# The memory's norm in a hybrid encoder layer: squares beside the last head but one, root and scaling beside the last head

## The chip, the cores and the metric

The kernel runs on the 8 cores of one Trainium2 chip. Each core has TensorE (matrix products), VectorE, ScalarE, GpSimd, SyncE (which here only issues transfers) and 16 DMA engines. The metric is the device time in microseconds of the slowest core.

## What is computed

One layer of a streaming encoder on 512 tokens of width 2048, in float32. What matters here:

```python
h = rms_norm(x, ln_mix);   x = x + hybrid_mixer(h, ...)          # 4 groups of 4 heads, then w_mix_out
h = rms_norm(x, ln_cross); m = rms_norm(mem, ln_mem)             # mem: 256 x 2048
x = x + cross_attention(h, m, w_cross_q, w_cross_kv, w_cross_o)
h = rms_norm(x, ln_mlp);   x = x + squared_relu_mlp(h, w_mlp_up, w_mlp_down)
return rms_norm(x, ln_final)

def rms_norm(x, gain):
    return x * rsqrt(mean(x * x, axis=-1) + 1e-6) * gain
```

The change concerns the factor `rsqrt(mean(mem * mem) + eps)` of the 256 memory tokens.

## The kernel before

Each core owns 64 of the 512 tokens and computes alone; nothing is exchanged. It gets the tokens up to its own (zeros ahead of them). The first part computes the input projection for all its tokens in slabs of 128 columns ("narrow" slabs, 16 x 3 products each, lines 610 to 612) and of its own tokens ("own" slabs), and beside the slabs the 16 heads of the mixer. The heads are generators (`delta`, `retention`, `gla`, `stick`), one for each engine, which a fixed plan steps beside the slabs: the last four are the stick-breaking heads `stick(0)` to `stick(3)`. `stick(2)`, the last head but one, runs beside the last narrow slab; `stick(3)` runs after it, between the first mixing slabs.

The second part multiplies the rows of every further weight matrix as they come ("wide" slabs, 128 x 2048, 1 MB each): 16 of `w_mix_out` (MIX, the mixing slabs), 16 of `w_cross_q`, 16 of the keys, 16 of the values, 16 of `w_cross_o`, 64 up and 64 down of the MLP. The order on each engine is the order in which the code is written; there is no scheduler. SyncE fetches slab g into buffer g % 13 of `ring_raw` as soon as slab g-13 is used. ScalarE rounds it into `ring_hi` (3 buffers; `wide_hi`, line 1391), VectorE takes the rest, raw minus high, into `ring` (`wide_lo`, line 1993), and TensorE multiplies both (lines 1004 and 1007). Slabs 0 to 3 are split within `stick(3)`.

The memory: ScalarE issues its load into `mem_n` (line 1508) two slabs ahead of the end of the first part, and right behind it that of the core's own x (line 1509). In mixing slab 5 `memory_norm` on ScalarE squares the two tiles of 128 tokens with a sum (line 1432) into the scratch `z`, and takes logarithm and exponential of the sums (lines 1150 and 1151); `memory_norm` on VectorE scales both tiles in place (line 2053). From slab 6 on `turn_memory` on TensorE transposes eight pieces (line 1040), which `memory_hi` (line 1438) and `memory_lo` (line 2058) split, one beside each of slabs 8 to 15.

A stick-breaking head on ScalarE: scores in (line 1367), values, absolute value, exponential and logarithm (lines 1370 to 1372), exponential `sb_x` (line 1377), which TensorE's products `mix_ps<-sb_x,vtok` (line 682) wait for, then `norm` (lines 1162, 1150, 1151). On VectorE it ends with `y_own` (line 1592).

Of the kernel before, what the change touches and what calls it, by code (L numbers as in the profile page):

```python
# [10 lines left out]
ACT = mybir.ActivationFunctionType  # L11
AX = mybir.AxisListType

P = 128
# [114 lines left out]
def build(nc, x_cols, mem, positions, w_first, gla_w_up, dn_a_log, dn_dt_bias, w_mix_out, w_cross_q, w_key_t, w_value,  # L129
          w_cross_o, w_small, vec_cols, conv_cols, w_mlp_up, w_mlp_down, inv_freq, out):  # L130

    D, S = x_cols.shape
    NMEM = mem.shape[0]
    KT, NT, MT = D // P, S // P, NMEM // P
    DFF = w_mlp_up.shape[1]
    GW = D // 4
    NH = GW // P
# [67 lines left out]
    MIX, QUERY, KEY = 0, 1, 2  # L205
# [13 lines left out]
    DEAD_AT, PARTS_AT, RET_AT, TOP_AT = 158208, 174592, 186400, 210976  # L219
# [32 lines left out]
    with ExitStack() as ctx:  # L252
# [3 lines left out]
        on = {name: ctx.enter_context(nc.semaphore(name)) for name in SEMS}  # L256
# [20 lines left out]
        def at(offset, name, shape, dt=F32):  # L277

            with ExitStack() as parts:
                if offset:  # L280
                    alloc(parts)(f"under_{name}", [P, offset // 4])
                return alloc(parts)(name, shape, dt)
# [7 lines left out]
        z = at(32768, "z", [P, 4, S])  # L290
        st = at(KV_AT, "st", [P, KT, 2, T], F32R)
        mem_n = at(RET_AT + 8192, "mem_n", [P, MT, D])
# [1 line left out]
        x_g = at(PARTS_AT + 4096, "x_g", [P, KT, T])  # L294
        key_st = at(PARTS_AT, "key_st", [P, KT, 2, T], F32R)
        rst = at(PARTS_AT + 8192, "rst", [P, T])
        mem_c = at(PARTS_AT + 8448, "mem_c", [P, 2, MT])
        s_cols = at(PARTS_AT + 8480, "s_cols", [T, 4, NH])
        q_cols = at(PARTS_AT + 8544, "q_cols", [T, 3])
        x_t = at(TOP_AT, "x_own", [P, KT, T])  # L300
# [828 lines left out]
        def _(act):  # L1129
            chain = Chain(act, on["act_chain"])  # L1130
            fn = nc.scalar.activation
# [17 lines left out]
            def rsqrt(dst, src, scale):  # L1149
                chain.link(fn(dst, src, ACT.Ln, scale=scale, bias=eps_col[:]))  # L1150
                return fn(dst, dst, ACT.Exp, scale=-0.5)
# [211 lines left out]
            def stick(hd):  # L1363
                head = H_SB + hd
                head_starts(head)
                act.wait_ge(on["sb_scores"], hd + 1)
                fn(sb_x[:], M[3][:, 0:NT * T], ACT.Copy, scale=QSCALE).then_inc(on["sb_x"], 1)
                values(head)
                act.wait_ge(on["sb_masked"], hd + 1)
                chain.link(fn(sb_l[:], sb_x[:], ACT.Abs))  # L1370
                chain.link(fn(sb_l[:], sb_l[:], ACT.Exp, scale=-1.0))
                fn(sb_l[:], sb_l[:], ACT.Ln, bias=1.0).then_inc(on["sb_l"], 1)
                if hd == NH - 1:
                    act.wait_ge(on["slab_mul"], SLABS)
                    wide_hi(2)
                act.wait_ge(on["sb_z"], hd + 1)
                fn(sb_x[:], sb_x[:], ACT.Exp).then_inc(on["sb_w"], 1)
                if hd == NH - 1:
                    wide_hi(3)
                norm(head)  # L1380
                yield SEG
# [43 lines left out]
                act.wait_ge(on["x_added"], 4 + b + 1)  # L1425
                fn(x_sq[:, block_tiles(b)], x_t[:, block_tiles(b)], ACT.Square).then_inc(on["x_squared"], 1)

            def memory_norm():
                act.wait_ge(on["mem_in"], 16)
                scratch = z[:].rearrange("p b s -> p (b s)")  # L1430
                for mt in range(MT):
                    chain.link(fn(scratch, mem_n[:, mt], ACT.Square, accum_out=mem_c[:, 0, mt:mt + 1]))
                rsqrt(mem_c[:, 1], mem_c[:, 0], 1.0 / D).then_inc(on["mem_rstd"], 1)

            def memory_hi(j):
                act.wait_ge(on["mem_turned"], j + 1)
# [82 lines left out]
            for e in range(len(SIZE)):  # L1519
                for i in range(SIZE[e]):  # L1520
                    g = FIRST[e] + i
                    late = e - 1 in LATE_FOLD
                    if e and not late and e != VALUE and i == 0:

                        copy_products(e - 1)
                    if KEY < e < VALUE and i == 2:
                        copy_products(e - 1)
                    if e == DOWN:
                        for b in range(3):
                            if i == block_done(b) + 2:  # L1530
                                tail_copy(b)
                    if g > IN_TAIL and not (e == VALUE and 2 <= i <= HI + 1):
                        wide_hi(g)
                    if e == DOWN:
                        for b in range(2):
                            if i == block_done(b) + 4:
                                tail_square(b)
                    if KEY + 1 < e <= VALUE and i == 1:
                        score_low(e - 2)
                    if KEY < e < VALUE and i == 3:  # L1540
                        if e > KEY + 1:
                            score_exp(e - KEY - 2)
                        key_hi(e - 1)
                    if e == VALUE and i == 1:
                        attend_memory()
                    if e and not late and e != VALUE and i == 0:
                        finish(e - 1)
                    if e > UP and i == 1:
                        copy_products(e - 1)
                    if e > UP and i == 2:  # L1550
                        finish(e - 1)
                    if e in (QUERY, UP) and i == 5:
                        token_rstd((QUERY, UP).index(e))
                    if e == MIX and i == 5:
                        memory_norm()
                    if e == MIX and 8 <= i < 16:
                        memory_hi(i - 8)
            tail_square(2)
# [6 lines left out]
        def _(dve):  # L1565
# [405 lines left out]
            def stick(hd):  # L1971
                yield HOP
                dve.wait_ge(on["sb_masked"], hd + 1)
                chain.link(ts(sb_m[:], sb_x[:], -1.0, 0.0, ALU.mult, ALU.min))
                if hd == NH - 1:
                    wide_lo(1)
                dve.wait_ge(on["sb_l"], hd + 1)
                tt(sb_m[:], sb_m[:], sb_l[:], ALU.subtract).then_inc(on["sb_keep"], 1)
                if hd == NH - 1:
                    wide_lo(2)  # L1980
                dve.wait_ge(on["sb_cum"], hd + 1)
                tt(sb_x[:], sb_x[:], M[4][:, 0:NT * T], ALU.add).then_inc(on["sb_z"], 1)
                if hd == NH - 1:
                    wide_lo(3)
                y_out(Y_SB + hd, H_SB + hd)
                yield SEG


            def wide_lo(g):

                dve.wait_ge(on["wide_hi"], g + 1)
                if g < FIRST[DOWN + 1] - 1:
                    tt(ring[g % RING][:], ring_raw[g % RING][:], f32(ring_hi[g % HI][:]), ALU.subtract).then_inc(  # L1993
                        on["wide_lo"], 1)
                    return
                for h, at in enumerate((slice(0, D // 2), slice(D // 2, D))):
                    dve.wait_ge(on["wide_hi"], g + 1 + h)
                    tt(ring[g % RING][:, at], ring_raw[g % RING][:, at], f32(ring_hi[g % HI][:, at]), ALU.subtract).then_inc(
                        on["wide_lo"], 1)
# [50 lines left out]
            def memory_norm():  # L2050
                dve.wait_ge(on["mem_rstd"], 1)
                for mt in range(MT):
                    ts(mem_n[:, mt], mem_n[:, mt], mem_c[:, 1, mt:mt + 1], None, ALU.mult).then_inc(on["mem_normed"], 1)
# [104 lines left out]
            for e in range(len(SIZE)):  # L2158
                for i in range(SIZE[e]):
                    g = FIRST[e] + i  # L2160
                    if e and e - 1 not in LATE_FOLD and e != VALUE and i == 0:
                        finish(e - 1)
                    if KEY + 1 < e < VALUE and i == 1:
                        score_in(e - 2)
                    if e == VALUE and i == 1:
                        attend_memory()
                    if KEY < e < VALUE and i == 3:
                        key_lo(e - 1)
                    if g > IN_TAIL and not (e == VALUE and 1 <= i <= HI + 1):
                        wide_lo(g)  # L2170
                    if KEY + 1 < e < VALUE and i == 3:
                        weigh(e - KEY - 2)
                    if e == QUERY and i == 7:
                        query_scales()
                    if e > UP and i == 2:
                        finish(e - 1)
                    if e == MIX and i == 5:
                        memory_norm()
                    if e == MIX and 8 <= i < 16:
                        memory_lo(i - 8)  # L2180
                    if e == DOWN:
                        for b in range(3):
                            if i == block_done(b) + 3:
                                tail_add(b)
                        for b in range(2):
                            if i == block_done(b) + 5:
                                tail_sum(b)
# [66 lines left out]
```

## Time and profile before

| | us |
|---|---|
| median of three runs | 1245.63 (1243.72 to 1273.89) |
| the profiled execution's own time | 1243.23 |
| its span on the slowest core, core 5 | 1241.5 |
| its spans on the other cores | 1232.8 to 1239.6 |
| busy: TensorE, VectorE, ScalarE | 1113.8, 811.0, 638.1 |

Times of rows are microseconds from the first instruction of the core they belong to. The cores' first instructions don't lie on one another, so the same step stands at other times on another core. "x2" behind an operation is how many of it one row merges; in square brackets stands how long the engine was idle before it, and what it waited for. A share of busy time is a mean over stages with different limits, so the stages have to be read apart.

### The profile page before, as it was taken

Reading aid. Unit: us, or ns where it says so; the run is one execution under the profiler, and the core shown is the slowest. Engines: PE = TensorE matmul, PEld = TensorE weight load, DVE = VectorE, ACT = ScalarE, POOL = GpSimd, SP = SyncE. Lnnn points to the kernel's source line nnn. Section 1 sums busy time; section 2 is a strip of 40 time slices with the busy share of each in tenths; the row PEclk is TensorE's granted clock in tenths of the full one; section 3 lists DMA queues with packets and bytes.
Section 4 is the critical chain, followed back from the end, with each engine's and each line's share of the span. In section 5 each row is a group of like instructions: output and inputs, shape, how many; then the busy total and the mean of one; then the engine's idle time right before and its main releaser. Section 6 shows DMA issues by size and latency. Waiting matters only on the chain.

```text
span 1241.5 us, 15672 instructions; the slowest of 8 cores (1232.8 to 1241.5 us)
## 1 busy us (share of the span) xinstructions
PE 1113.8 (90%) x6574; PEld 880.6 (71%) x6574; DVE 811.0 (65%) x853; ACT 638.1 (51%) x657; POOL 39.1 (3%) x118
## 2 busy tenths in 40 slices
PE   5899999999999999999879899998998787867776
PEld 3788788888888888888656788676666555544444
DVE  4685546364533354423788775897998787777777
ACT  5532222223112332234777875786877666666665
POOL 6000000000001200000000000000000000000000
PEclk9799999999999999899889999989988999999999
DMA  8454233232342145117899993999999999999995
GB/s 258 170 161 149 99 136 105 100 136 72 133 137 100 70 136 170 68 68 253 286 343 333 346 352 104 314 346 346 332 346 341 335 345 337 338 343 341 335 345 179
DMA packets 45240, 285.83 MB, mean 230 GB/s; under 512 B 8929, under 2 KB 8945, under 8 KB 11122
## 3 DMA queue, kind: packets, MB, share of 16 engines
q1 hardware_dynamic: 42496, 282.17, 66.1%
q10 hardware_dynamic: 2674, 2.67, 0.7%
q8 instruction: 52, 0.85, 0.3%
q14 instruction: 18, 0.15, 0.0%
HBM read 284.29 MB, written 0.52 MB: 229 GB/s over the span
## 4 chain that ended last, share of the span: by engine, by line
PE 57%; DMA 21%; DVE 15%; ACT 5%; issue 1%; SPq 1%; DVEq 0%; POOLq 0%; ACTq 0%
DMA ring_raw<-in_w_mlp_down_dram 16%; DVE ring L1993 11%; PE slab_ps L610 10%; PE slab_ps L612 9%; PE slab_ps L611 9%; PE slab_ps L642 6%; PE mix_ps L1007 4%; DMA ring_raw<-in_w_mlp_up_dram 4%; PE mix_ps L1004 3%; ACT ring_hi L1391 3%; PE slab_ps L1017 2%; PE mix_ps L1017 1%; DMA w_raw<-in_w_first_dram 1%; PE mix_ps L1047 1%; PE slab_ps L1007 1%
## 5 line engine op out<-in xcount | busy, mean ns | idle before, releaser
L1993 DVE TENSOR_TENSOR ring<-ring_raw,ring_hi 128x2048 fp32r<-128x2048 f32 x207 | 466.3, 2288 | 82.0 <-ACT ring_hi L1391 81.7
L1391 ACT ACTIVATE ring_hi<-ring_raw 128x2048 fp32r<-128x2048 f32 (+1 forms) x209 | 394.9, 1908 | 108.2 <-DMA ring_raw<-in_w_mlp_down_dram 63.0
L610 PE MATMUL slab_ps<-act,w_hi 128*128 128x512 f32 (+1 forms) x496 | 213.9, 431 | 13.2 <-DVE act L1605 13.2
L612 PE MATMUL slab_ps<-act,w_lo 128*128 128x512 f32 (+1 forms) x496 | 197.4, 398 | 0.0
L611 PE MATMUL slab_ps<-act,w_hi 128*128 128x512 f32 (+1 forms) x496 | 197.0, 397 | 0.0
L1007 PE MATMUL mix_ps<-ring,st 128*128 128x512 f32 x400 | 127.8, 433 | 10.3 <-DVE ring L1993 9.2
L1004 PE MATMUL mix_ps<-ring_hi,st 128*128 128x512 f32 x400 | 124.5, 425 | 10.0 <-ACT ring_hi L1391 5.1
L610 PEld LDWEIGHTS slab_ps<-act,w_hi 128*128 128x128 f32 (+1 forms) x496 | 94.1, 190 | 35.9 <-issue 18.7
L612 PEld LDWEIGHTS slab_ps<-act,w_lo 128*128 128x128 f32 (+1 forms) x496 | 94.0, 189 | 22.9 <-issue 1.0
L1007 PEld LDWEIGHTS mix_ps<-ring,st 128*128 128x128 f32 x400 | 78.4, 207 | 43.5 <-DVE ring L1993 29.1
L611 PEld LDWEIGHTS slab_ps<-act,w_hi 128*128 128x128 f32 (+1 forms) x496 | 94.5, 190 | 16.5 <-issue 1.7
L1004 PEld LDWEIGHTS mix_ps<-ring_hi,st 128*128 128x128 f32 x400 | 81.9, 207 | 29.5 <-ACT ring_hi L1391 6.6
L1575 DVE TENSOR_TENSOR w_lo<-w_raw,w_hi 128x2048 fp32r<-128x2048 f32 (+1 forms) x31 | 70.1, 2262 | 40.9 <-ACT w_hi L1141 33.2
L642 PEld LDWEIGHTS slab_ps<-own_x,own_raw 128*128 128x128 f32 x704 | 81.1, 192 | 1.1
L642 PE MATMUL slab_ps<-own_x,own_raw 128*128 128x64 f32 x704 | 81.8, 275 | 0.0
L1141 ACT ACTIVATE w_hi<-w_raw 128x2048 fp32r<-128x2048 f32 x30 | 57.3, 1911 | 37.4 <-PE slab_ps L612 33.3
L1007 PE MATMUL slab_ps<-ring,u_st 128*128 128x512 f32 x96 | 35.6, 453 | 34.9 <-DVE ring L1993 34.8
L1585 DVE TENSOR_TENSOR kv<-slab_ps,rstd 128x512 f32<-128x512 f32 x30 | 20.7, 691 | 64.9 <-PE slab_ps L612 64.8
L1007 PEld LDWEIGHTS slab_ps<-ring,u_st 128*128 128x128 f32 x96 | 15.1, 193 | 54.2 <-DVE ring L1993 53.7
L1007 PE MATMUL slab_ps<-ring,st 128*128 128x512 f32 x112 | 41.7, 456 | 12.8 <-DVE ring L1993 11.8
L1004 PE MATMUL slab_ps<-ring_hi,st 128*128 128x512 f32 x112 | 39.7, 438 | 11.1 <-ACT ring_hi L1391 6.3
L1162 ACT ACTIVATE sq<-mix_ps 128x64 f32<-128x64 f32 x16 | 3.6, 226 | 83.2 <-PE mix_ps L829 41.2
(397 smaller groups left out, 1314.3 us busy)
## 6 DMA issues: line engine op xcount, KB each, us to landing
ring_raw<-in_w_mlp_up_dram SPq DMA_DIRECT2D x64, 1024.0 KB, 25.9
ring_raw<-in_w_mlp_down_dram SPq DMA_DIRECT2D x64, 1024.0 KB, 33.5
w_raw<-in_w_first_dram SPq DMA_DIRECT2D x30, 1024.0 KB, 5.6
own_raw<-in_w_first_dram SPq DMA_DIRECT2D x26, 1024.0 KB, 5.6
ring_raw<-in_w_mix_out_dram SPq DMA_DIRECT2D x16, 1024.0 KB, 10.8
ring_raw<-in_w_cross_q_dram SPq DMA_DIRECT2D x16, 1024.0 KB, 14.6
ring_raw<-in_w_key_t_dram SPq DMA_DIRECT2D x16, 1024.0 KB, 13.4
ring_raw<-in_w_value_dram SPq DMA_DIRECT2D x16, 1024.0 KB, 10.0
```

What stands on the lines that cost most here:

```text
L610: mm(ps, wh, xh, start=first, stop=False)
L611: mm(ps, wh, xl, start=False, stop=False)
L612: return mm(ps, wl, xh, start=False, stop=last)
L642: last = mm(ps, own_slab(w)[:, k * P:(k + 1) * P], x(k), start=k == 0, stop=k == KT - 1)
L1004: mm(wide(e, b)[:], stationary(e, i, b), ring_hi[g % HI][:, b * S:(b + 1) * S], start=i == 0, stop=False)
L1007: last = mm(wide(e, b)[:], stationary(e, i, b), ring[g % RING][:, b * S:(b + 1) * S], start=False, stop=i == SIZE[e] - 1)
L1017: last = mm(folded_half(e, h)[:, k % HK], z[:, k // 4, k % 4 * P:(k % 4 + 1) * P], fold_rows[:], start=True, stop=True)
L1141: fn(w_hi[:, n % HI1, 0:size], raw_slab(n)[:, 0:size], ACT.Copy).then_inc(on["slab_hi"], 1)
L1391: fn(ring_hi[g % HI][:, lo:up], ring_raw[g % RING][:, lo:up], ACT.Copy).then_inc(on["wide_hi"], 1)
L1575: tt(lo_slab(n)[:, 0:size], raw_slab(n)[:, 0:size], f32(w_hi[:, n % HI1, 0:size]), ALU.subtract).then_inc(on["slab_lo"], 1)
L1585: tt(kv[:, NARROW[n][1]], narrow_ps(n)[:], rstd[:], ALU.mult).then_inc(on["slab_out"], 1)
L1993: tt(ring[g % RING][:], ring_raw[g % RING][:], f32(ring_hi[g % HI][:]), ALU.subtract).then_inc(on["wide_lo"], 1)
```

## The change

The squares are taken in four halves (two of each tile) into a scratch of their own, in `stick(2)` on ScalarE, between the logarithm of the head (line 1372) and its last exponential (line 1377). In `stick(3)` ScalarE adds the half sums, and takes logarithm and exponential, ahead of the high half of slab 2. VectorE scales the memory in `stick(3)`, ahead of the low half of slab 3. Both calls in mixing slab 5 are gone. The memory's load stays where it was.

```diff
-        mem_c = at(PARTS_AT + 8448, "mem_c", [P, 2, MT])
+        mem_c = at(TOP_AT + 11264, "mem_c", [P, 2, 2 * MT])
+        mem_sq = at(TOP_AT + 4096, "mem_sq", [P, D // 2])
...
                 fn(sb_l[:], sb_l[:], ACT.Ln, bias=1.0).then_inc(on["sb_l"], 1)
+                if hd == NH - 2:
+                    memory_squares()
                 if hd == NH - 1:
+                    memory_rstd()
                     act.wait_ge(on["slab_mul"], SLABS)
                     wide_hi(2)
...
-            def memory_norm():
+            def memory_squares():
                 act.wait_ge(on["mem_in"], 16)
-                scratch = z[:].rearrange("p b s -> p (b s)")
                 for mt in range(MT):
-                    chain.link(fn(scratch, mem_n[:, mt], ACT.Square, accum_out=mem_c[:, 0, mt:mt + 1]))
-                rsqrt(mem_c[:, 1], mem_c[:, 0], 1.0 / D).then_inc(on["mem_rstd"], 1)
+                    for h in range(2):
+                        at = 2 * mt + h
+                        chain.link(fn(mem_sq[:], mem_n[:, mt, h * D // 2:(h + 1) * D // 2], ACT.Square,
+                                      accum_out=mem_c[:, 0, at:at + 1]))
+
+            def memory_rstd():
+                for mt in range(MT):
+                    chain.put(fn(mem_c[:, 1, mt:mt + 1], mem_c[:, 0, 2 * mt:2 * mt + 1], ACT.Identity,
+                                 bias=mem_c[:, 0, 2 * mt + 1:2 * mt + 2]))
+                chain.sync()
+                rsqrt(mem_c[:, 1, 0:MT], mem_c[:, 1, 0:MT], 1.0 / D).then_inc(on["mem_rstd"], 1)
...
-                    if e == MIX and i == 5:
-                        memory_norm()
...
                 if hd == NH - 1:
+                    memory_norm()
                     wide_lo(3)
...
-                    if e == MIX and i == 5:
-                        memory_norm()
```

The first `stick` piece and the definitions are ScalarE's, the last two pieces VectorE's.

On ScalarE, in `stick(2)` beside the last narrow slab, this stood in a row before (`sb_x` and `sb_l` are the head's scores, `ring_hi1` is mixing slab 1's high half):

```order
L1370 ACTIVATE sb_l<-sb_x 128x256 [waits sb_masked]
L1371 ACTIVATE sb_l<-sb_l 128x256 [waits act_chain]
L1372 ACTIVATE sb_l<-sb_l 128x256 [waits act_chain]
L1377 ACTIVATE sb_x<-sb_x 128x256 [waits sb_z]
L1162 ACTIVATE sq<-mix_ps0 128x64 [waits o_ready]
L1150 ACTIVATE nrm<-mix_ps1,eps_col 128x64 [waits norm_sum]
L1151 ACTIVATE nrm<-nrm 128x64 [waits act_chain]
L1391 ACTIVATE ring_hi1<-ring_raw1 128x2048 [waits x_in1,slab_mul]
```

And with the change:

```order
L1371 ACTIVATE sb_l<-sb_x 128x256 [waits sb_masked]
L1372 ACTIVATE sb_l<-sb_l 128x256 [waits act_chain]
L1373 ACTIVATE sb_l<-sb_l 128x256 [waits act_chain]
L1437 ACTIVATE mem_sq,mem_c<-mem_n 128x1024 [waits mem_in]
L1437 ACTIVATE mem_sq,mem_c<-mem_n 128x1024 [waits act_chain] x3
L1381 ACTIVATE sb_x<-sb_x 128x256 [waits sb_z,act_chain]
L1163 ACTIVATE sq<-mix_ps0 128x64 [waits o_ready]
L1151 ACTIVATE nrm<-mix_ps1,eps_col 128x64 [waits norm_sum]
L1152 ACTIVATE nrm<-nrm 128x64 [waits act_chain]
L1395 ACTIVATE ring_hi1<-ring_raw1 128x2048 [waits x_in1,slab_mul]
```

The four half squares stand between the logarithm of the head and the exponential, and their first waits for the memory's load.

On VectorE, from the last head into the mixing slabs (`ring3` to `ring6` are the low halves of slabs 3 to 6), before:

```order
L1982 TENSOR_TENSOR sb_x<-sb_x,mix_ps4 128x256 [waits sb_cum]
L1993 TENSOR_TENSOR ring3<-ring_raw3,ring_hi0 128x2048 [waits wide_hi]
L1592 SCALAR_TENSOR_TENSOR y_own<-mix_ps3,vecs,nrm 128x64 [waits norm_ready]
L2157 TENSOR_TENSOR st<-y_own,st 128x4x64 [waits st_hi]
L1993 TENSOR_TENSOR ring4<-ring_raw4,ring_hi1 128x2048 [waits wide_hi]
L1993 TENSOR_TENSOR ring5<-ring_raw5,ring_hi2 128x2048 [waits wide_hi]
L2053 TENSOR_SCALAR mem_n<-mem_n,mem_c 128x2048 [waits mem_rstd]
L2053 TENSOR_SCALAR mem_n<-mem_n,mem_c 128x2048
L1993 TENSOR_TENSOR ring6<-ring_raw6,ring_hi0 128x2048 [waits wide_hi]
```

With the change:

```order
L1992 TENSOR_TENSOR sb_x<-sb_x,mix_ps4 128x256 [waits sb_cum]
L2064 TENSOR_SCALAR mem_n<-mem_n,mem_c 128x2048 [waits mem_rstd]
L2064 TENSOR_SCALAR mem_n<-mem_n,mem_c 128x2048
L2004 TENSOR_TENSOR ring3<-ring_raw3,ring_hi0 128x2048 [waits wide_hi]
L1602 SCALAR_TENSOR_TENSOR y_own<-mix_ps3,vecs,nrm 128x64 [waits norm_ready]
L2168 TENSOR_TENSOR st<-y_own,st 128x4x64 [waits st_hi]
L2004 TENSOR_TENSOR ring4<-ring_raw4,ring_hi1 128x2048 [waits wide_hi]
L2004 TENSOR_TENSOR ring5<-ring_raw5,ring_hi2 128x2048 [waits wide_hi]
L2004 TENSOR_TENSOR ring6<-ring_raw6,ring_hi0 128x2048 [waits wide_hi]
```

The two scalings of the memory have moved from between slabs 5 and 6 to ahead of slab 3, which the last head's `y_own` stands behind.

## Rows read from the trace of the kernel before

**Rows 1.** the page's slices of the span, 40 equal ones, GB/s moved
```profile
GB/s 258 170 161 149 99 136 105 100 136 72 133 137 100 70 136 170 68 68 253 286 343 333 346 352 104 314 346 346 332 346 341 335 345 337 338 343 341 335 345 179
```

**Rows 2.** stages: busy us of each engine, its count, granted clock, DMA share, GB/s
```profile
597.00:636.00 39.00, 31.15 (x128) 22.20 (x128) 35.36 (x30) 31.32 (x35) 0.00 (x0) 0.91 0.99 333
...
745.00:779.00 34.00, 33.30 (x206) 29.86 (x207) 19.13 (x29) 18.76 (x32) 0.00 (x0) 1.00 0.36 119
...
913.00:1241.50 328.50, 250.71 (x995) 175.22 (x994) 258.51 (x140) 212.96 (x134) 0.00 (x0) 0.95 0.95 325
```

**Rows 3.** the chain that ended last: mixing slabs, where transfers begin
```profile
595.85 3.70 ACT ring_hi L1391 x2
599.55 1.90 ACT z L1432 x2
...
603.52 0.31 ACT mem_c L1150
604.09 2.48 DVE mem_n L2053 x2
...
913.76 22.70 DMA ring_raw<-in_w_mlp_up_dram
```

**Rows 4.** VectorE's timeline, mixing slabs: start us, us, line, operation
```profile
597.78 4.49 DVE L1993 TENSOR_TENSOR ring<-ring_raw,ring_hi 128x2048 fp32r<-128x2048 f32 x2 [1.37 <-ACT ring_hi L1391]
...
629.41 2.28 DVE L1993 TENSOR_TENSOR ring<-ring_raw,ring_hi 128x2048 fp32r<-128x2048 f32 x1
...
632.39 2.28 DVE L1993 TENSOR_TENSOR ring<-ring_raw,ring_hi 128x2048 fp32r<-128x2048 f32 x1
```

**Rows 5.** ScalarE's timeline beside the last head but one
```profile
561.93 0.40 ACTq L1508 DMA_DIRECT2D mem_n<-in_mem_dram  x1
...
569.09 0.42 ACT L1372 ACTIVATE sb_l<-sb_l 128x256 f32<-128x256 f32 x1
573.76 0.42 ACT L1377 ACTIVATE sb_x<-sb_x 128x256 f32<-128x256 f32 x1 [4.25 <-DVE sb_x L1982]
```

**Rows 6.** landing of the memory's load on cores 5, 4 and 2
```profile
DMA to landing us min/median/max: 12.5/12.5/12.5
...
DMA to landing us min/median/max: 9.5/9.5/9.5
...
DMA to landing us min/median/max: 13.5/13.5/13.5
```

**Rows 7.** ScalarE's groups by form: busy us, mean ns, idle before
```profile
L1432 ACT ACTIVATE z<-mem_n 128x2048 f32<-128x2048 f32 x2 | 3.8, 1909 | 0.0
...
L1391 ACT ACTIVATE ring_hi<-ring_raw 128x1024 fp32r<-128x1024 f32 x2 | 2.0, 1056 | 0.6 <-DMA ring_raw<-in_w_mlp_down_dram 0.6
```

**Rows 8.** TensorE's timeline in the last two heads
```profile
575.22 1.00 PE L682 MATMUL mix_ps<-sb_x,vtok 128*128 128x64 f32 x8
...
584.08 0.43 PE L927 MATMUL mix_ps<-sb_m,tri_keep 128*128 128x64 f32 x2 [1.55 <-DVE sb_m L1978]
```

**Rows 9.** short stretches, core 5, then core 0: TensorE busy, clock, DMA, GB/s
```profile
570.00:570.85 0.85, 0.85 (x5) 1.00 1.01 424
...
585.30:586.15 0.85, 0.85 (x6) 0.53 0.84 337
...
591.25:592.10 0.85, 0.85 (x6) 0.50 0.85 318
592.10:592.95 0.85, 0.85 (x6) 0.95 0.35 145
...
577.00:590.00 13.00, 10.09 (x58) 1.00 0.97 303
```

**Rows 10.** core 3 in the last head: VectorE, then TensorE
```profile
583.36 2.29 DVE L1993 TENSOR_TENSOR ring<-ring_raw,ring_hi 128x2048 fp32r<-128x2048 f32 x1 [2.29 <-ACT ring_hi L1391]
586.06 0.28 DVE L1592 SCALAR_TENSOR_TENSOR y_own<-mix_ps,vecs,nrm 128x64 f32<-128x64 f32 x1 [0.41 <-ACT nrm L1151]
...
588.65 0.73 PE L1004 MATMUL slab_ps<-ring_hi,st 128*128 128x512 f32 x2 [1.37 <-ACT ring_hi L1391]
```

## The prediction

> **What bounds the kernel now.** I read the page first, then the stages, the chain of waits, and last the engines' own timelines. In the page's slices the reader sees the weights' stream near 340 GB/s in every slice from the 21st on but the 25th, with 104 GB/s, and the last [rows 1]. The stages explain that slice: from 745 to 779 us, beside the attention to the memory, the DMA engines are only 36% busy, because the 13 ring buffers are full; beside the mixing slabs and in the MLP they are 99% and 95% busy [rows 2]. Up to 913 us the chain that ended last runs over the compute engines, and from 913.76 us on it is mostly transfers of the MLP's slabs [rows 3]. So the last 328 us are bound by the weights' stream. That stream restarts when attention begins to free ring buffers, and from there its length is fixed; the stop before it is long (34 us at 36%), so a compute shift of some microseconds before 779 us is neither absorbed by an empty ring nor by a late transfer. I take it as passed on one to one, in both directions. What the change does between 562 and 636 us is therefore what it does to the end.
>
> In that stretch the chain shows the mixing slabs waiting: ScalarE splits slabs 4 and 5 (595.85 us, 3.70), then squares the memory (599.55 on), takes the root (603.52 on), VectorE scales it (604.09, 2.48), and only then come slab 6 and its successors [rows 3].
>
> **What is removed: the gap between slabs 5 and 6.** VectorE has the longest queue of the stage. It starts slab 4's low half at 597.78 and slab 15's at 632.39 us, and the two starts before show one slab with its two memory pieces as a period of 2.98 us [rows 4]. Two low halves took 4.49 us, 2.24 each. Without the scaling and the wait for the root, VectorE runs slabs 4 to 8 (5 x 2.24 = 11.2), the first two memory pieces (2.98 - 2.2 = 0.8) and six periods (17.9): 29.9 us from 597.78 to slab 15's start, at 627.7. Before it was 34.6. **Gain 4.7 us.** ScalarE stays ahead of this: its 1.9 us per slab and two conversions of the memory per slab end before VectorE's 2.98. The other end: a low clock of TensorE in the first of these slabs, which before hides behind the squares, could take back about 1, leaving 3.7.
>
> **What is added to ScalarE beside the last head but one.** The four half squares are put ahead of the exponential of that head's scores, which the same in-order engine issues. They need the memory in SBUF. The load is issued at 561.93 us as before, and ScalarE has done the logarithm at 569.5 [rows 5], but the load takes 12.5 us to land on this core, 9.5 on the quickest and 13.5 on the slowest [rows 6]: 574.4 us here. So ScalarE stands still from 569.5 to 574.4, then computes. A 128x1024 copy takes 1056 ns and a full square 1909 ns [rows 7]; the two full squares with their reads of the sum took 603.52 - 599.55 = 3.97 us [rows 3], 0.08 each beyond the squares, so I take 1.06 + 0.09 = 1.15 for a half and 4.6 us for four. They end at 579.0 us. The exponential, at 573.76 before [rows 5], then starts 5.24 us late. TensorE wants its result at 575.22 us [rows 8], 1.04 us after it was done, so **TensorE stalls 4.2 us**. Queued behind the exponential on ScalarE are this head's square and root, the high half of slab 1 and all of the last head, and on VectorE the y of this head; nothing overtakes, everything from here is late by the same 4.2. With landings of 9.5 and 13.5 us the stall is 1.2 and 5.2; over the eight cores (mean landing 11.8 us) it is 3.5. The slowest core decides the time, though the cores share the stream later on, so I carry 3.9.
>
> The memory's load has company: the core's own x is fetched right behind it, and slabs of weights on SyncE's queue beside it. The row's 12.5 us is with that traffic. The Trainium skill, DMA: Bandwidth & Descriptors, "Issuing engines are not separate DMA queues", says that transfers started by ScalarE and SyncE share the same 16 engines and interleave, so ScalarE's own queue buys no priority. By that rule most of the 12.5 us is the others' share; 2.1 MB alone at the 424 GB/s of a row here [rows 9] would, as my estimate, land some 8 us after issue, no stall would be left, and the sum would come out near -4. By the row it is what follows, and I take the row, since the change takes no transfer out of that stretch.
>
> **The clock after a stall.** Before the last head TensorE waits 1.55 us for VectorE [rows 8], its granted clock falls to about half (1.2 GHz) at 585.4 us and is back at 2.4 GHz at 592.1 [rows 9]. On core 0 a gap of the same place left the clock at 1.00 from 577 to 590 us [rows 9], and the other six cores are like it. After a stall of about 4 us I expect the fall nearly everywhere. This low stretch lasts 6.7 us; part of it passes in the stall itself. With 3 to 6 us of work at half rate after the restart, 1.5 to 3 us are lost; nothing if the clock holds. I take **+2.0**.
>
> **Root and scaling beside the last head.** On ScalarE: two 128x1 adds, a logarithm and an exponential of 128x2 (603.52 to 604.06 before [rows 3]), with the adds about 1.0 us, ahead of slab 2's high half. On VectorE: 2.48 us of scaling ahead of slab 3's low half. Where that half waited 2.29 us for ScalarE [rows 10], the scaling fits in, but the wait shifts by the 1.0: slab 3's low half would start at about 584.4 instead of 583.36, end at 586.8, and y, at 586.06 before, would start at 586.8 [rows 10]. The conversion of y and the high half of slab 4, for which TensorE waited at 588.65, follow: **+0.8**. Where TensorE runs this stretch at half clock, as on core 5, it is the late one and the cost is 0 to 0.3. Between 0 and 1.2, I carry 0.7.
>
> The other edits (mem_c and the scratch at new addresses, no z as scratch) take no time that a row shows; no DMA is moved, and SyncE's queue is the same.
>
> **Sum.** 3.9 + 2.0 + 0.7 - 4.7 = **+1.9 us**. The profiled execution took 1243.23 us around a span of 1241.5 on the slowest core; the median of the runs is 1245.63 with 1243.72 the lowest. On the median: 1247.5.
>
> **Rivals.**
> 1. *The load decides less than it seems, and the gain shows (slightly faster).* If the slowest core's chain is not the one with the late memory, or the 4 us stall meets no clock fall: 1.2 (core 4's landing) + 0 + 0.3 - 4.7 = -3.2, to 1242.4. For: three of eight cores have landings below 10.5 us. Against: the core that ended last has 12.5. Chance 0.2.
> 2. *The stall costs the clock twice (slower).* The fall after the first stall reaches over to the last head, whose own gap of 1.55 us grows with a slower TensorE and gives a second low stretch on all cores, which only one core had: 5.2 + 3.3 + 3.3 + 0.8 - 3.7 = +8.9, to 1254.5. It decides if TensorE is seen near half clock twice between 577 and 600 us. Chance 0.15.
> 3. *The gap between the slabs does not close.* TensorE, at low clock there or short of ring buffers, takes VectorE's place: a gain of 2 instead of 4.7, so +4.6, 1250. Against it: the granted clock is 1.00 in most of the stretch and VectorE, not TensorE, is the engine that the chain runs over there. Chance 0.15.
> 4. *The tail swallows all.* If the weights' stream from 779 us is set by what all cores draw and not by each restart, nothing arrives: 1245.6. HBM Reference, Specifications, in the Trainium skill, has two cores share one domain, about 358 GB/s each when both stream; the 333 and 325 GB/s of the stages [rows 2] agree. By that rule a late core's partner would stream faster in the meantime, which would halve a difference between partners but not a shift of both. Its chance, 0.1, is within the range anyway.
>
> The forecast as computed keeps 0.4: **1247.5 us**. The range, 8 in 10, takes in rivals 1, 3 and 4 and the bounds of stall and clock: 1241 to 1254. All cases lie within 0.7% of the median, and 2% (25 us, about what a measurement of this kernel can tell from no change) would need a stall several times larger than the load's longest landing. Same 0.97, slower 0.02, faster 0.01.
>
> **What the changed profile would show.** If right: the half squares start at the landing of the memory, 9 to 14 us after its issue, and end 4.6 us later; the exponential of that head follows at once; TensorE has a wait of 1.2 to 5.2 us for it in the last narrow slab and a granted clock near half after it; slab 6's high half follows slab 5's with no square between, and slab 4's to slab 15's low halves start 30 us apart; the 36% stretch of the DMA remains. Wrong would be: a memory that lands before the logarithm ends, a TensorE wait for the root or the scaling, or an end that does not move with the attention's end.

## The result, and the profile after

The change makes the kernel slightly slower: over 21 runs each its median is 1249.98 us against 1248.22, and the ratio is **1.0025 (95% interval 1.0015 to 1.0035)**, +3.1 us (1.9 to 4.4). The medians hold all runs; ratios, intervals and means of timed runs leave out the runs in which one half of the chip's cores had a lower clock and the time was some per cent longer. The prediction was 1247.5 us, +1.9 on the median it had, in a range of 1241 to 1254. Against the limit of 2% this is the same time.

The profiled execution ends last on core 0, with a span of 1247.5 us. The chain that ended last, where the change is; columns: start us, length, what.

```profile
557.66 13.76 DMA mem_n<-in_mem_dram
571.45 1.16 ACT mem_sq L1437 x2
...
576.17 0.42 ACT sb_x L1381
576.64 1.97 PE mix_ps L683 x8
...
599.73 0.30 DVE y_own L1602
...
602.30 11.10 DVE ring L2004 x5
```

Where the chain of before has two squares, a root and two scalings between slabs 5 and 6 [rows 3], it now has slabs 4 to 8 in one run. In their place stands a transfer: the memory's load, 13.8 us of it, with nothing else to follow. ScalarE's timeline on the same core shows what the chain waits in:

```profile
557.66 0.40 ACTq L1520 DMA_DIRECT2D mem_n<-in_mem_dram  x1
...
564.82 0.42 ACT L1373 ACTIVATE sb_l<-sb_l 128x256 f32<-128x256 f32 x1
571.45 1.06 ACT L1437 ACTIVATE mem_sq<-mem_n 128x1024 f32<-128x1024 f32 x1 [6.21 <-DMA mem_n<-in_mem_dram]
572.41 0.19 ACT L1437 ACTIVATION_READ_ACCUMULATOR mem_sq<-mem_n 128x1 f32 x1
572.63 1.06 ACT L1437 ACTIVATE mem_sq<-mem_n 128x1024 f32<-128x1024 f32 x1
...
576.17 0.42 ACT L1381 ACTIVATE sb_x<-sb_x 128x256 f32<-128x256 f32 x1
```

The wait of 6.21 us is idle time of ScalarE; the four halves follow 1.18 us apart, and the exponential, the counterpart of the last of [rows 5], starts 11.4 us behind the logarithm instead of 4.7. TensorE waits for it. First core 0, where the load landed 13.8 us after its issue, then core 2, with the earliest landing, 9.6 us:

```profile
576.64 1.97 PE L683 MATMUL mix_ps<-sb_x,vtok 128*128 128x64 f32 x8 [5.53 <-ACT sb_x L1381]
```
```profile
572.14 1.10 PE L683 MATMUL mix_ps<-sb_x,vtok 128*128 128x64 f32 x8 [1.33 <-ACT sb_x L1381]
```

The eight products after the long wait take 1.97 us, after the short one 1.10: before it was 1.00 [rows 8]. The granted clock of cores 0 and 4, in the last heads and then in the first mixing slabs (columns as in [rows 2], TensorE alone):

```profile
575.00:590.00 15.00, 11.84 (x54) 0.77 0.36 105
590.00:605.00 15.00, 12.51 (x50) 0.78 0.73 253
```
```profile
575.00:590.00 15.00, 13.43 (x79) 1.00 0.72 281
590.00:605.00 15.00, 12.48 (x54) 1.00 0.82 315
```

On core 0 nearly half of both stretches is at 1.2 GHz. On core 4, with a stall of 2.40 us, none is.

What was to be gained is there. VectorE's mixing slabs on core 0, slab 4's and slab 15's low halves:

```profile
602.30 11.10 DVE L2004 TENSOR_TENSOR ring<-ring_raw,ring_hi 128x2048 fp32r<-128x2048 f32 x5 [1.38 <-ACT ring_hi L1395]
...
632.02 2.28 DVE L2004 TENSOR_TENSOR ring<-ring_raw,ring_hi 128x2048 fp32r<-128x2048 f32 x1
```

They start 29.7 us apart; before, on core 5, 34.6 [rows 4]. And the stop of the weights' stream beside the attention is still there, the 25th number of the page's row (168 GB/s; 104 in [rows 1]):

```profile
GB/s 256 169 160 145 103 135 107 98 136 75 129 136 102 68 136 169 68 80 204 284 338 344 329 345 168 309 343 340 330 340 339 335 340 339 334 344 337 338 341 171
```

Read off the timelines of all eight cores, as means in us, the kernel falls into these stretches. "A" runs from the issue of x_own's load (just behind the memory's) to slab 4's low half, "B" to slab 15's, "C" from slab 47's low half, the last of the keys, to slab 63's, the last of the values, with the attention in it; the last is the mean of the cores' spans. The rows of the experiments belong to three further chips, so their last column compares only loosely.

```
                            A (least to most)       B      C     mean span
before                      32.6 (32.2 to 35.4)   34.6   65.8   1236.7
the change                  40.3 (35.0 to 44.2)   29.7   65.0   1240.4
early load                  33.8 (33.1 to 35.9)   29.8   63.9   1227.6
everything hidden           33.8 (32.6 to 35.9)   29.8   65.0   1230.0
squares only                39.2 (35.2 to 42.9)   32.2   65.0   1237.5
before, early load          34.2 (32.6 to 35.9)   34.7   64.6   1235.5
filled stall                38.0 (36.3 to 41.2)   29.8   63.9   1232.9
early load, squares only    33.0 (32.6 to 35.8)   32.2   65.4   1234.2
wait only                   33.0 (32.2 to 34.5)   34.6   64.6   1234.0
early load, squares twice   40.7 (38.9 to 42.9)   29.7   64.6   1238.1
hidden, attention filled    33.4 (32.6 to 35.9)   29.8   63.5   1236.0
before, attention filled    33.4 (32.2 to 35.4)   34.6   63.5   1239.6
hidden, both filled         32.6 (32.6 to 32.6)   29.7   63.5   1236.3
```

For the change: +7.7 in A, -4.9 in B, +2.8 together. Its mean span grew by 3.7 and its slowest core by 6.0; the rest of the difference lies outside A and B.

### The profile page after: what moved, and what is told of

It is laid out like the page before. It is cut to its first block, busy times and chain, and to the rows that moved or that the text cites. A ratio compares the mean times of both kernels' runs of the same rounds, so it can differ in the third digit from the quotient of the medians.

```text
span 1247.5 us, 15679 instructions; the slowest of 8 cores (1232.1 to 1247.5 us)
## 1 busy us (share of the span) xinstructions
PE 1112.5 (89%) x6574; PEld 876.3 (70%) x6574; DVE 810.8 (65%) x853; ACT 638.8 (51%) x663; POOL 38.1 (3%) x118
## 4 chain that ended last, share of the span: by engine, by line
PE 55%; DMA 23%; DVE 16%; ACT 4%; issue 1%; SPq 0%; DVEq 0%; POOLq 0%; ACTq 0%
DMA ring_raw<-in_w_mlp_down_dram 16%; DVE ring L2004 13%; PE slab_ps L611 9%; PE slab_ps L613 8%; PE slab_ps L612 8%; PE slab_ps L643 6%; DMA ring_raw<-in_w_mlp_up_dram 4%; PE mix_ps L1008 3%; ACT ring_hi L1395 2%; PE slab_ps L1018 2%; PE mix_ps L1005 2%; PE mix_ps L1018 2%; DMA x_all<-in_x_dram 1%; PE slab_ps L1008 1%; PE mix_ps L1048 1%
## 5 line engine op out<-in xcount | busy, mean ns | idle before, releaser
L1005 PE MATMUL mix_ps<-ring_hi,st 128*128 128x512 f32 x400 | 120.4, 413 | 10.0 <-ACT ring_hi L1395 5.1
L1008 PEld LDWEIGHTS mix_ps<-ring,st 128*128 128x128 f32 x400 | 75.9, 200 | 48.7 <-DVE ring L2004 34.1
L1005 PEld LDWEIGHTS mix_ps<-ring_hi,st 128*128 128x128 f32 x400 | 78.6, 200 | 30.4 <-ACT ring_hi L1395 7.3
L1585 DVE TENSOR_TENSOR w_lo<-w_raw,w_hi 128x2048 fp32r<-128x2048 f32 (+1 forms) x31 | 70.1, 2262 | 40.1 <-ACT w_hi L1142 32.6
L1008 PE MATMUL slab_ps<-ring,st 128*128 128x512 f32 x112 | 41.2, 451 | 13.6 <-DVE ring L2004 12.3
```

Source lines behind the costliest of these rows:

```text
L1005: mm(wide(e, b)[:], stationary(e, i, b), ring_hi[g % HI][:, b * S:(b + 1) * S], start=i == 0, stop=False)
L1008: last = mm(wide(e, b)[:], stationary(e, i, b), ring[g % RING][:, b * S:(b + 1) * S], start=False, stop=i == SIZE[e] - 1)
L1585: tt(lo_slab(n)[:, 0:size], raw_slab(n)[:, 0:size], f32(w_hi[:, n % HI1, 0:size]), ALU.subtract).then_inc(on["slab_lo"], 1)
```

## The experiments

The theory carried over from the prediction is **theory 1**: what the change adds is ScalarE's in-order wait for the memory's landing ahead of the exponential, with the squares behind it, and the low clock that follows TensorE's stall. Its rivals: **theory 2**, the end of the kernel takes no shift over; **theory 3**, the squares' own time delays, wherever the load lands. Each ratio is to the kernel before in runs on the same chip. Kernel 1 below is that of experiment 1, and so on.

**1. The load one narrow slab earlier.**

```diff
+                if w == SLABS - 3:
+                    act.wait_ge(on["heads_done"], H_GLA + NH + 1)
+                    act.dma_start(mem_n[:], mem.rearrange("(a p) d -> p a d", p=P)).then_inc(on["mem_in"], 16)
                 if w == SLABS - 2:
                     act.wait_ge(on["heads_done"], H_GLA + NH + 1)
-                    act.dma_start(mem_n[:], mem.rearrange("(a p) d -> p a d", p=P)).then_inc(on["mem_in"], 16)
```

> The change, with the memory's load issued one narrow slab (about 15.6 us) earlier; x_own's load stays. Theory 1 (the added time is ScalarE's wait for the memory's landing, and TensorE's clock after it): the memory has landed before the logarithm of the last head but one, the half squares start at once and end 4.7 us later, the exponential is late by under 1 us, TensorE has no wait for it and no low clock follows; from x_own's issue to slab 4's low half 32.9 us (32.2 before, 35.0 to 44.2 in the change), slab 4's to slab 15's 29.7. Against the kernel before -4.2 us, ratio 0.9966. Theory 2 (the last part of the kernel is set by what all cores draw and takes no shift over): ratio 1.000 in spite of the shorter stretch. Theory 3 (the squares' own 4.7 us on ScalarE are what delays, wherever the load lands): TensorE still waits some 3 us, ratio about 1.000.

Measured: ratio **0.9984 (0.9974 to 0.9993)**, 1237.13 against 1239.49 us. ScalarE on core 1:

```profile
565.42 0.42 ACT L1373 ACTIVATE sb_l<-sb_l 128x256 f32<-128x256 f32 x1
565.75 1.04 ACT L1437 ACTIVATE mem_sq<-mem_n 128x1024 f32<-128x1024 f32 x1
...
570.46 0.42 ACT L1381 ACTIVATE sb_x<-sb_x 128x256 f32<-128x256 f32 x1
```

The first half square follows the logarithm at once, and no core's TensorE waits for the exponential. Theory 3 falls: 4.7 us of squares fit in. Over the timed runs the mean of the eight cores' spans is 4.3 us shorter (1228.7 against 1233.0), as expected; the slowest core, which is the time, is only 2.3 to 2.5 us earlier. Theory 2 falls as well, for the mean of the cores. But a difference between the mean and the slowest core is left to explain.

**2. Everything hidden.** As 1, one half square in stick(1), three in stick(2), root and scaling in stick(2):

```diff
                 if hd == NH - 2:
-                    memory_squares()
-                if hd == NH - 1:
-                    memory_rstd()
+                    memory_squares((1, 2, 3))
...
                 fn(sb_x[:], sb_x[:], ACT.Exp).then_inc(on["sb_w"], 1)
+                if hd == NH - 3:
+                    memory_squares((0,))
+                if hd == NH - 2:
+                    memory_rstd()
...
-                if hd == NH - 1:
+                if hd == NH - 2:
                     memory_norm()
```

> As the first, and the pieces laid into ScalarE's and VectorE's idle times: one half square after the exponential of stick(1), three in stick(2) after the logarithm, adds and root after the exponential of stick(2), the scaling on VectorE in stick(2). Theory 1: nothing of it shows; 32.2 us from x_own's issue to slab 4's low half, then 29.7. -4.9 us, ratio 0.996, 0.7 us below the first kernel: that 0.7 is the price of root and scaling beside the last head. Theory 2: ratio 1.000. If root and scaling there are free, it equals the first.

Measured: **0.9990 (0.9981 to 0.9999)**. In the stretches it does what was expected: A is 32.6 us on the five cores whose clock stays at 1.00 in it, 0.5 less than in kernel 1, B 29.7 to 29.9. So root and scaling beside the last head cost 0.5 us. Yet the time is not better than kernel 1's: -1.3 us, 3.6 short of the sum, and the mean of the cores fell by 3.1 us, not by 4.9. That is a miss, and it opened theory 4 below.

**3. The squares alone,** root and scaling back in mixing slab 5, the load as before.

```diff
                 if hd == NH - 1:
-                    memory_rstd()
...
-                    memory_norm()
                     wide_lo(3)
...
+                    if e == MIX and i == 5:
+                        memory_rstd()
...
+                    if e == MIX and i == 5:
+                        memory_norm()
```

> One part of the change alone: the half squares beside the last head but one, adds, root and scaling back in mixing slab 5; the load as before. Theory 1: the first stretch as in the change less 0.7 (about 39.6 us on the mean of the cores against 32.6), the second 34.6 less the 1.8 us that VectorE waited for the root, 32.8. Sum +5, ratio 1.004, slower than the change. Theory 3 expects the same; theory 2 1.000. If the squares in the slabs cost more than VectorE's wait of 1.8, the second stretch is shorter than 32.8.

Measured: **1.0052 (1.0034 to 1.0070)**, +6.2 us; B is 32.2. So the squares beside the head without the other half of the gain cost as much as the change or more; the two intervals just touch, and the chips differ. The mean of the cores is +3.9, the slowest core +6.2. That the latest landing makes the slowest core, so that the time pays more than the mean, is my reading and no run here separates it: in the profile the two latest cores (13.7 and 13.6 us) end at 1245.0 and 1240.3, and core 1 with 11.8 at 1243.6.

**4. The kernel before with the early load.** The edit of 1 on the kernel before.

> The kernel before, with the memory's load alone issued one narrow slab earlier. Theory 1: nothing waits for it in the kernel before, so 0 within 1 us, ratio 1.000; this tells what of the first two kernels' gain is the load's. If the load beside x_own's and the mixing slabs' had cost something, it would be faster by up to 1 us.

Measured: **1.0009 (0.9996 to 1.0022)**. The load's place alone gains nothing. (A begins 0.4 us earlier in all kernels with the early load, since its issue no longer stands ahead of x_own's: 32.6 there is the 32.2 of before.)

**5. The stall filled.** The change, with products that nobody reads ahead of the wait:

```diff
+                if hd == NH - 2:
+                    for n in range(16):
+                        mm(M[5][:], act_hi[:, n % KT, 0:P], act_hi[:, n % KT], start=True, stop=True)
                 pe.wait_ge(on["sb_w"], hd + 1)
```

> The change, with 16 products of 128x512 into an unused PSUM bank, read by nobody, put on TensorE ahead of its wait for the exponential of the last head but one (3.7 us at full clock, inside the stall of 1.3 to 5.7 us). Theory 1 (part of the change's price is the low clock that follows the stall): where the memory lands late the stall is the same length but filled, no low clock follows, and from x_own's issue to slab 4's low half those cores need 32.2 + 4.5 + 1.0 = 38 instead of 42 to 44; the cores with an early landing pay up to 2.5 for products that outlast the stall. Against the kernel before 1.0005 to 1.001 instead of 1.0025. If the low clock were not a part of the price, the late cores would stay at 42 to 44 and the ratio at 1.0025 or above.

Measured: **1.0002 (0.9988 to 1.0016)**. Core 6, with a landing of 13.8 us as core 0 of the change has it:

```profile
569.73 3.79 PE L935 MATMUL mix_ps<-act 128*128 128x512 f32 x16
575.43 1.10 PE L683 MATMUL mix_ps<-sb_x,vtok 128*128 128x64 f32 x8 [1.91 <-ACT sb_x L1384]
```

The products of the head, as late as before the filling, now take 1.10 us and not 1.97. A of this core is 41.2 us instead of 44.2; a core with 10.7 us of landing has 36.3, where the change's, with 10.6, has 35.3. The clock of TensorE just behind the wait and, later, beside the last head, first on core 0 of the change, then on core 6 with the stall filled (columns as above):

```profile
576.00:583.00 7.00, 6.36 (x20) 0.52 0.02 4
590.00:597.00 7.00, 7.00 (x27) 0.52 0.95 316
```
```profile
575.00:582.00 7.00, 6.57 (x39) 1.00 0.06 9
585.50:592.00 6.50, 6.50 (x24) 0.50 0.96 334
```

The first low stretch is gone, the second stayed. So about 3 of the up to 12 us that a late core pays are the clock just after the stall, shown. It is less than the 5 I had expected, and the second fall is still there.

**6. Early load, squares alone.** Edits 1 and 3 together.

> The change with the memory's load one narrow slab earlier, and adds, root and scaling back in mixing slab 5: the squares alone, hidden. Theory 1: 32.6 us in the first stretch (root and scaling there cost 0.5, 33.1 with them), 32.2 in the second instead of 34.6 and 29.7. Of the 4.9 us that the second stretch gave, the squares are 2.4 and the root with the scaling 2.5. Sum -2.4 us; in time 0.998 to 1.000, as the slowest cores also take what the clock does in the attention.

Measured: **0.9999 (0.9989 to 1.0009)**. B is 32.2 and A 32.6 on seven cores, as expected: of the 4.9 us of B, the squares are 2.4 and root and scaling 2.5. The time shows nothing of the 2.4, and here even the mean of the cores is 0.9 us longer. That is a miss for the passing on one to one. In its profile five of eight cores have 66.5 us in C, and four have 48.5 to 48.9 us from slab 15 to slab 31, where the other four have 45.9 to 46.9; what the kernel before would show on this chip there, no trace tells.

**7. The wait without the squares,** in the kernel before.

```diff
+                if hd == NH - 2:
+                    act.wait_ge(on["mem_in"], 16)
```

> The kernel before, with ScalarE waiting for the memory's landing where the half squares of the change stand, and computing nothing there. Theory 1: the landing alone, 9.5 to 13.9 us after the issue, holds the exponential of 11.8 us after the issue by 2.1 at most, and TensorE, which needs it 1.04 us after its end, by 0 to 1.1: stretch one 32.2 to 33.5, ratio 1.000 to 1.001. If waiting for the load were the whole price of the change, it would be at 1.0025 or above.

Measured: **1.0002 (0.9993 to 1.0011)**. Core 2, with the latest landing of all traces, 14.0 us:

```profile
573.83 0.88 PE L682 MATMUL mix_ps<-sb_x,vtok 128*128 128x64 f32 x6 [1.00 <-ACT sb_x L1379]
```

TensorE's wait is one microsecond at the most: waiting for the load fits nearly into ScalarE's idle time, as the squares do; only both in a row do not. Small waits are not harmless on every core, though. Cores 0 and 5 waited 0.48 and 0.41 us, had the clock at half beside the last head, and took 34.5 us in A, where core 6 after 0.42 us took 32.9.

**8. Early load, squares twice.**

```diff
                 if hd == NH - 2:
                     memory_squares()
+                    memory_squares()
```

> The change with the memory's load one narrow slab earlier and the four half squares made twice (the second time over the first, 9.4 us of ScalarE). Theory 1 (only the end of the squares counts, not whether ScalarE waits or computes before it): TensorE waits 4.1 us on every core alike, low clock after it on most; stretch one 37 to 44, stretch two 29.7; as slow as the change or slower, 1.002 to 1.005. If it were the load's traffic or its wait as such, it would be as the early load with single squares, 0.9984.

Measured: **1.0033 (1.0021 to 1.0045)**. TensorE's wait is the same on all eight cores, here core 0:

```profile
573.45 0.90 PE L683 MATMUL mix_ps<-sb_x,vtok 128*128 128x64 f32 x3 [3.94 <-ACT sb_x L1382]
```

3.94 us against 4.1 expected, and the price of the change without any wait for a load. What counts is when ScalarE reaches the exponential. Mean and slowest core both move by 4.3 us. A is still 38.9 to 42.9 us behind eight equal waits: on three cores (2, 6 and 7) the clock falls a second time beside the last head, and those have 42.5 to 42.9.

**Theory 4** came out of kernels 2 and 6. Stretch C takes 63.5 us on some cores and 66.5 on others in the change and in kernels 1 to 8; on the kernel before it is 63.5 to 68.2. In kernel 2 the three cores that were late anyway had 66.5, and core 4 too. TensorE's wait there, and its clock behind it on core 1 (66.5) and on core 3 (63.5); columns as above:

```profile
739.50 0.58 PE L1059 MATMUL mix_ps<-ident,score 64*128 64x64 f32 x6 [1.07 <-DVE score L2091]
```
```profile
738.00:744.00 6.00, 4.93 (x35) 0.83 1.02 430
744.00:750.00 6.00, 6.00 (x30) 0.60 0.40 161
```
```profile
730.00:736.00 6.00, 4.93 (x43) 1.00 0.99 345
736.00:742.00 6.00, 5.94 (x46) 1.00 0.47 165
```

Both cores wait as long, and in one the clock falls. My reading was that a shift from earlier stages changes, core by core, whether later waits meet a fall of the clock, and that a gain can be given back there. Being late alone doesn't decide it: in kernel 1 one of the two late cores had 66.5 (core 0), the other 63.6 (core 4). If the theory holds, filling that wait must bring the gain out.

**9 to 11. The attention filled,** in kernel 2 (9), in the kernel before (10), and in kernel 2 together with the last head's wait of 1.55 us (11):

```diff
+                for _ in range(5):
+                    mm(BANKS[0][:], both_parts(st[:, 0]), mem_t[:, 0, 0:2].rearrange("p k m -> p (k m)"), start=True,
+                       stop=True)
                 turn_weights(HEADS_BUT_LAST, 1)
...
+                if hd == NH - 1:
+                    for n in range(7):
+                        mm(M[5][:], act_hi[:, 0, 0:P], act_hi[:, 1], start=True, stop=True)
                 pe.wait_ge(on["sb_keep"], hd + 1)
```

> The kernel with everything hidden (the second one), and five products of 128x512, read by nobody, on TensorE ahead of its 1.07 us wait for the first weights of the attention. Theory 4 (what the hidden kernel lacks of its 4.9 us is given back by TensorE's clock in the attention: that stage takes 63.5 or 66.5 us, and in the hidden kernel the late cores are the ones with 66.5): the stage takes 63.6 on all eight cores, the mean of the cores' spans falls by another 1 to 2 us, and the time by 1.5 to 3: ratio 0.997 instead of 0.999. If the clock there is not the cause, it stays at 0.999, or 0.9995 with the products' own time. If it is, but the last part of the kernel swallows the shift, the stage is 63.6 and the ratio 0.999.

> The kernel before with the same five products there and nothing else. It has 63.5 or 66.5 us in that stage too, by core, so theory 4 gives the mean of the cores about 1.5 us back, and less to the time, as its late cores had 63.5 in most looks: ratio 0.9985 to 1.000. The difference to the one above is then the moved norm's: 0.998.

> As the first of these three, with seven more such products ahead of TensorE's 1.55 us wait in the last head, after which late cores have a low clock (stretch one 35.9 instead of 32.6). Theory 4 holds there too: 32.6 to 32.9 on all cores, the late cores 3 us earlier, ratio 0.995. If filling one gap only moves the fall to the next, the stretch after takes longer by as much and the ratio stays at 0.997.

Measured, all on one chip: hidden and filled **0.9952 (0.9939 to 0.9965)**, before and filled **0.9993 (0.9981 to 1.0006)**, hidden with both filled **0.9946 (0.9933 to 0.9959)**. C is 63.5 or 63.6 us on all 24 cores. A late core of kernel 9, core 3:

```profile
737.65 1.29 PE L1073 MATMUL slab_ps<-mem_t,st 128*128 128x512 f32 x5
738.88 0.58 PE L1059 MATMUL mix_ps<-ident,score 64*128 64x64 f32 x6
```
```profile
738.00:744.00 6.00, 6.00 (x49) 1.00 1.00 369
744.00:750.00 6.00, 5.94 (x46) 1.00 0.66 274
```

With the attention filled in both, hiding the norm is worth 0.9952 against 0.9993, 5.1 us; the timed runs of kernels 9 and 10 put side by side give 4.5 us (2.7 to 6.2). Without the filling it was 1.3 us (kernel 2). So the slowest core now gains about what stretch B gives, 4.9, and that filling the attention's wait frees most of it is shown, across two chips. The ratio of 9 is better than I had expected (0.997), that of 10 is as expected.

The mean of the cores tells a more modest story. Between kernels 10 and 9 it falls by 3.3 us, not by 4.9, and without the filling it had fallen by 3.1 (kernel 2). Filling gave the mean about as much in the kernel before (1.3 us) as in the hidden one (1.4). In the profiles a part of the rest is given back just behind the mixing slabs: from slab 15 to slab 31 kernel 9 takes 47.3 us in the mean, kernel 10 46.5, and three cores of kernel 9 take 48.9 to 49.0. The clock there on core 1 (48.9) and on core 0 (45.8) of kernel 9:

```profile
624.00:639.00 15.00, 11.02 (x42) 0.54 0.99 341
```
```profile
631.00:646.00 15.00, 11.47 (x56) 0.77 1.00 343
```

No run fills the waits there, so what it would return stays open. Filling the last head too makes A 32.6 on every core, but its ratio does not differ from 9's by more than the intervals; in its profile the stretch from slab 15 to slab 31 had become longer still (48.0 us), so part of a gain from a filled wait seems to move on. Kernels 9 and 11 beat the kernel before on the same chip, and by their ratios the change.

## Why the prediction was right, and where a step was off

- **The gain between the mixing slabs**: forecast 4.7 us, measured 4.9 in the mean, 29.7 us on every core. Right, with VectorE without a gap from slab 4 on.
- **The stall beside the last head but one**: forecast 1.2 to 5.2, mean 3.5; measured 1.33 to 5.66, mean 3.9, with landings of 9.6 to 13.9 us. The mechanism is shown by taking each half away: early load (no stall), wait alone (at most 1.0), squares twice without a wait (3.94 everywhere). The period of a half square was 1.18, not 1.15.
- **The clock after the stall** is the term that was mis-sized. Forecast +2.0 in the one stretch, 1.5 to 3. Of the 7.7 us in A, 3.9 are the stall and 0.5 root and scaling, which leaves 3.3 in the mean, and on cores 0, 1, 3 and 5 some 6 us: there the clock was low after the stall and again beside the last head, what rival 2 had described for all cores. It came true on four of eight, cores 0, 1, 3 and 5, with landings of 11.6 to 13.9 us; core 7, with 13.9, was low for longer after the stall (0.66) and only shortly again. "Nearly everywhere" was too much for the fall right after the stall: cores 4 and 6 waited 2.40 and 2.11 us and kept 1.00. About 3 us of it on a late core are shown by filling the stall; the rest is read from the clocks only.
- **Root and scaling beside the last head**: forecast 0.7, measured 0.5.
- **One to one to the end**: rival 4 is refuted, as shifts do reach the end, but their size held for some kernels only. The mean of the cores moved by -4.3 us where -4.2 was expected (kernel 1) and by +4.3 with the squares twice, but by -3.1 where -4.9 was expected (kernel 2) and by +0.9 where -2.4 was (kernel 6). The slowest core takes yet other amounts, +6.2 where the mean moved +3.9, -2.3 where it moved -4.3. A cause that the prediction had not priced is a fall of the clock in later stages, met by some cores and not by others. Kernels 9 and 10 show it for the attention and the slowest core; what takes the rest of the mean is read from the profiles and not shown, and so is the share of the latest landings.
- **The Trainium skill's rule** of the shared 16 engines (DMA: Bandwidth & Descriptors, "Issuing engines are not separate DMA queues"): the trace agrees that ScalarE's queue brings no priority, the load took 9.6 to 13.9 us. The estimate beside it, 8 us for a load alone, no run here shows, and 2.1 MB at the 424 GB/s it starts from are 4.9 us; the prediction does not say what the other 3 are.
- **Rivals 1 and 3** did not occur: the time rose clear of zero, and no core's stretch B was longer than 29.7.

The sum of +1.9 against +3.1 measured (1.9 to 4.4) lies at the edge of the interval, with the clock's and the slowest core's share too small. Stretches A and B together give +2.8.

## What to carry to other kernels

A step may be moved into an engine's idle time only from the moment its input is there: compare landing plus work with the next instruction's time on that in-order engine, and move the load along with the step. Where cores or executions differ in a transfer's landing, cost the edit with the latest one too: here it meant 44 us instead of 35 in one stretch, and the slowest core is the time. If a gain that the stretches clearly show does not arrive, look at the granted clock behind TensorE's short waits further on before blaming bandwidth.

## What the runs showed of the hardware

- Two waits of TensorE of the same length, 1.07 us at the same instruction in the attention, are followed by 1.2 GHz on one core and by 2.4 GHz on another, 3 us apart over the stretch.
- Cheap products that nobody reads, in the place of a wait of 1.07 us, kept the clock at 1.00 in that stretch on 24 of 24 cores. Against the kernel before they were worth 6.0 us together with the hidden norm and 0.9 us (not clear of zero) without it; the hidden norm without them gave 1.3 us.
- Eight equal waits of 3.94 us were followed by one stretch at half clock on some cores and by two on others (38.9 to 42.9 us in A), and waits of 0.41 and 0.42 us, with the last head's wait of 1.5 us behind them, by half clock (1.2 GHz) beside the last head on one core and not on the other (kernel 7, cores 5 and 6).
- The landing of one and the same 2 MB load, issued at the same place of the program, varied from 9.4 to 14.0 us between cores and executions.
